# Second scan: convolution sums in PSUM, one slab rounded earlier, one copy left out

### What is the reference?

```python
qkv = jax.nn.silu(causal_depthwise_conv(qkv, conv_w))      # four taps
q, k = l2norm(q), l2norm(k)                                # heads repeated twice
...
a_low = jnp.where(strict, einsum('bhid,bhjd->bhij', kb, kc) * dmat, 0.0)
sol = triangular_solve(eye + a_low, rhs, lower=True, unit_diagonal=True)
u, w = sol[..., :dv], sol[..., dv:]
v_new = u - einsum('bhlk,bhkv->bhlv', w, state)
o = einsum('bhlk,bhkv->bhlv', qc * exp(gcum), state) + einsum('bhij,bhjv->bhiv', attn, v_new)
new_state = state * exp(g_last) + einsum('bhlk,bhlv->bhkv', k_dec, v_new)
...
o = rmsnorm_2(o, norm_w) * silu(z)
y_gdn = o @ w_gdn_up
```

### What does the change do?

The two convolution sums move from an SBUF buffer to PSUM banks 4 and 5. ScalarE rounds the next group's first slab ahead of the square of the output norm, and writes the next group's log decays (`logs`) after the outputs are placed, not between square and root. The copy of the first chunk's values into `R` goes; TensorE reads `vtok` itself for that chunk.

```diff
-        acc = c.sums[:, 0:2 * LAT].rearrange("p (j f) -> p j f", j=2)
+        acc = c.ps[:, 4:6, :]
...
-                            pe.wait_ge(r_ready, g * 4 + ch + 2)
-                            if ch == 0:
+                            if ch:
+                                pe.wait_ge(r_ready, g * 3 + ch + 1)
+                            else:
                                 pe.wait_ge(xy_ready, (g * 7 + 6) * 2 + 3)
                             for h in range(2):
-                                last = nc.tensor.matmul(c.ps[:, 1, h * P:(h + 1) * P], Y[:, ch, h, :], R_[:, h * P:(h + 1) * P], start=True, stop=True)
+                                last = nc.tensor.matmul(c.ps[:, 1, h * P:(h + 1) * P], Y[:, ch, h, :], R_[:, h * P:(h + 1) * P] if ch else vtok[:, 0, h * P:(h + 1) * P],
+                                                        start=True, stop=True)
...
+                    if more:
+                        m.rounds(act, ("z", i, 0))
                     act.wait_ge(o_ready, g * 4 + 5)
                     act.wait_ge(w_ready, g * 12 + 13)
                     nc.scalar.activation(flat(o_sq_), flat(o), ACT.Square).then_inc(o_sq, 1)
-                    if more:
-                        logs(g + 1)
                     act.wait_ge(gated, g + 2)
                     nc.scalar.activation(stat[:, 1, :], stat[:, 0, :], ACT.Sqrt, bias=c.eps, scale=1.0 / P).then_inc(root, 1)
                     if more:
                         take(i, 4)
-                        m.rounds(act, ("z", i, 0))
                         take(i, 5)
                         m.rounds(act, ("z", i, 1))
                     m.place(act, g, yt_full)
                     if more:
+                        logs(g + 1)
                         m.rounds(act, plan.late[i])
...
-                        else:
-                            nc.vector.tensor_copy(R_[:], vtok[:, 0, :]).then_inc(r_ready, 1)
-                            if x:
-                                m.move(dve, x, 1 if x[0] == "up" else 0)
+                        elif x:
+                            m.move(dve, x, 1 if x[0] == "up" else 0)
```

### What does the profiler show before the change?

How to read it: one execution, slowest core, us unless ns; L and a number is a source line. 1 busy time by engine, 2 the same in 40 slices (tenths; PEclk the granted TensorE clock), 3 DMA queues, 4 the chain that set the end, 5 groups by cost and what they waited for, 6 DMA issues and landing times. The chain is left out here.

```text
span 3722.0 us, 55722 instructions
## 1 busy us (share of the span) xinstructions
PE 3412.7 (92%) x22384; PEld 2885.6 (78%) x22384; DVE 2200.4 (59%) x3153; ACT 1305.0 (35%) x2142; POOL 1077.2 (29%) x458
## 2 busy tenths in 40 slices
PE   6988998999998978899999999999999998969998
PEld 4767887888887867788877888878877777748886
DVE  5668535655656586454464767754666676554334
ACT  4135433122122254332234555433343333333222
POOL 3220022222322210244423333333223323224442
PEclk8979999999998979999999999999999999979998
DMA  5430011322322600233322222221111111122221
GB/s 183 153 122 2 1 46 57 125 97 97 125 97 91 220 24 1 76 117 116 117 71 75 67 69 80 68 97 58 46 46 53 55 49 46 46 86 96 96 96 57
DMA packets 85645, 299.79 MB, mean 81 GB/s; under 512 B 13539, under 2 KB 14115, under 8 KB 84773
## 3 DMA queue, kind: packets, MB, share of 16 engines
q1 hardware_dynamic: 85124, 294.94, 23.4%
q10 hardware_dynamic: 288, 1.60, 0.1%
HBM read 292.30 MB, written 4.19 MB: 80 GB/s over the span
## 5 line engine op out<-in xcount | busy, mean ns | idle before, releaser
L278 POOL TENSOR_TENSOR mlp_slab_lo<-slab,mlp_slab_hi 128x1024 fp32r<-128x1024 f32 x144 | 361.8, 2515 | 481.7 <-ACT mlp_slab_hi L259 481.6
L278 POOL TENSOR_TENSOR slab_kept_lo<-slab,slab_kept_hi 128x1024 fp32r<-128x1024 f32 x105 | 260.7, 2483 | 745.3 <-ACT slab_kept_hi L259 745.1
L2084 DVE TENSOR_TENSOR mlp_hid_lo<-mlp_sq,mlp_hid_hi 128x512 fp32r<-128x512 f32 (+1 forms) x96 | 213.3, 2222 | 120.2 <-ACT mlp_hid_hi L2040 119.7
L259 ACT ACTIVATE mlp_slab_hi<-slab 128x1024 fp32r<-128x1024 f32 x144 | 151.7, 1057 | 372.5 <-PE banks L152 323.9
L150 PE MATMUL banks<-mlp_hid_hi,mlp_slab_hi 128*128 128x512 f32 (+1 forms) x768 | 279.6, 364 | 0.0
L151 PE MATMUL banks<-mlp_hid_lo,mlp_slab_hi 128*128 128x512 f32 (+1 forms) x768 | 278.8, 363 | 0.0
L152 PE MATMUL banks<-mlp_hid_hi,mlp_slab_lo 128*128 128x512 f32 (+1 forms) x768 | 278.6, 363 | 0.0
L278 POOL TENSOR_TENSOR gdn_slab_lo<-slab,gdn_slab_hi 128x1024 fp32r<-128x1024 f32 x48 | 119.2, 2488 | 339.1 <-ACT gdn_slab_hi L259 338.7
L2081 DVE TENSOR_TENSOR mlp_sq<-mlp_tmp 128x512 f32<-128x512 f32 (+1 forms) x96 | 101.2, 1054 | 177.9 <-ACT mlp_tmp L2035 177.9
L151 PE MATMUL banks<-hT_mlp_lo,mlp_slab_hi 128*128 128x512 f32 (+1 forms) x576 | 205.2, 356 | 0.0
L150 PE MATMUL banks<-hT_mlp_hi,mlp_slab_hi 128*128 128x512 f32 (+1 forms) x576 | 205.2, 356 | 0.0
(11 more groups left out here) (589 smaller groups left out, 9667.9 us busy)
## 6 DMA issues: line engine op xcount, KB each, us to landing
slab<-in_s_mlp_dram SPq DMA_DIRECT2D x192, 512.0 KB, 3.5
slab<-in_s_ssm_dram SPq DMA_DIRECT2D x72, 512.0 KB, 3.4
slab<-in_s_gdn_dram SPq DMA_DIRECT2D x72, 512.0 KB, 3.3
proj_vec_slab<-in_s_vec_proj_dram SPq DMA_DIRECT2D x64, 512.0 KB, 3.5
mlp_vec_slab<-in_s_vec_mlp_dram SPq DMA_DIRECT2D x64, 512.0 KB, 3.6
slab<-in_s_in_dram SPq DMA_DIRECT2D x32, 512.0 KB, 4.6
slab<-in_s_out_dram SPq DMA_DIRECT2D x24, 512.0 KB, 4.4
slab<-in_s_mod_dram SPq DMA_DIRECT2D x16, 512.0 KB, 4.7
```

What stands on the lines that cost most here:

```text
L259: self.nc.scalar.activation(hi, self.raw[s][:], ACT.Copy).then_inc(self.rounded, 1)
L278: self.nc.gpsimd.tensor_tensor(pair.lo[:], self.raw[u % slots][:], pair.hi[:].bitcast(F32), ALU.subtract).then_inc(self.split, 1)
L2084: nc.vector.tensor_tensor(hid.lo[:, u, :], sq[:, u % 2, :], hid.hi[:, u, :].bitcast(F32), ALU.subtract).then_inc(hid_ready, 1)
```

### What were the times without the change?

| what | value |
|---|---|
| median of 3 runs | 3726.78 us |
| the profiled execution, its own time | 3723.88 us |
| its span | 3722.0 us |
| PE busy | 3412.7 us (92%) |
| DVE busy | 2200.4 us (59%) |
| ACT busy | 1305.0 us (35%) |
| POOL busy | 1077.2 us (29%) |
| granted TensorE clock, mean | 0.953 |

### What was expected?

The prediction took TensorE to bound the stretch and summed removed waits, 17.5 + 7.9 + 2 = 27.4 us, from 3726.8 to about 3699 us. It predicted 3700 us, with a range of 3691 to 3711 us.

### What happened to the run time?

The kernel now needs 1.2% less time.

The changed kernel takes 3680.59 us (median; 3679.34 to 3686.95) against 3727.54 us before: 47.0 us less, a ratio of 0.9877 with a 95% interval of 0.986 to 0.9894.

A forecast was written before the change was run, and what follows sets the result against it.

The forecast's parts named there:

- Only what shortens its own waits counts: For the profiled stretch: TensorE is busy nearly throughout and bounds it, so only shortening TensorE's own waits saves time.
- The slab's wait: At seven changes between groups: rounding the next slab earlier lets GpSimd split earlier, saving 2.5 us each, 17.5 us.
- The copy into R: Seven waits of TensorE for this copy go, and what it then still waits for is ready before: 7.9 us.
- The convolution sums in PSUM: VectorE's convolution taps, 1253 ns on average and 120.3 us in all, get shorter; counted at 2 us.
- most of that lies off TensorE's path: Of the shorter convolution taps: the wait for the triangular system's first factor is only 5.4 us, so 2 us counted.
- The log decays: Eight activations of 387 ns per group leave the path to the norm's root, needed two columns later; counted as nothing.
- The strongest way to a slower kernel: Decays late for their products, 3.1 us in each of eight groups, and rounding delays the norm: about 3744 us; slower 0.03.

### Why was the prediction wrong?

It forecast 3700 us, from a sum of 27.4 us in removed waits; 3680.59 us were measured, 47.0 us less than before, outside of the range of 3691 to 3711 us.

**The main cause of the gain** is TensorE's waits in the second scan: 27.7 us less idle time in the seven groups from the first output norm to the last, 17.9 us of it the wait for the next group's first slab. With the earlier rounding and the later log decays alone the kernel took 3700.17 us, 26.6 us of the 47. The rest of the gain is TensorE's busy time, 14.8 us less with the same matmuls in those groups; of that, a clock that no longer falls to half after the waits is the larger part.

**"Only what shortens its own waits counts"**, TensorE being busy nearly throughout. This step failed: it counted the removed waits and nothing else. It took TensorE's busy time as fixed, but a wait could also make the matmuls behind it slower. Before, each of the seven groups had a granted clock of 0.98 or 0.96; after, six have 1.00 and the last 0.98. A run that let the slab come as late as before and filled TensorE's wait for it with useless matmuls shows that the fall comes from the wait: on the kernel with only the sums moved to PSUM, groups of 88.0 us became 86.5 us at a clock of 1.00, and the kernel went from 3711.97 to 3706.4 us. A mean of 0.98 over 88 us is one stretch of some 3.4 us at half clock, and 0.96 over 91 us is two: eight such stretches in the traces before, one after. At the 1.2 to 1.5 us that a group lost to one, seven fewer are worth 8 to 11 us (an estimate from these numbers). Most of the remaining 4 to 6 us of the 14.8 went step by step with the waits. In groups at a clock of 1.00, TensorE's busy time was 81.2 to 81.4 us with the waits for the slab and for the copy, 81.1 to 81.2 without the slab's, 80.8 to 81.1 without both, and 80.6 to 80.9 in the changed kernel, some 0.6 us a group in all. Why a wait adds to the busy time is not shown; matmuls that start 0.23 us apart are recorded as 0.39 us long, so the last one ahead of a wait counts 0.16 us that the next would have covered, which may be a part of it.

**The slab's wait, counted at seven changes between groups by 2.5 us, 17.5 us.** The mechanism was right: GpSimd's split now begins 1.3 us ahead of the output norm's sum of the squares, where it began 5.8 us behind it, GpSimd had the time, and no wait for a slab is left between the groups. The worth was mis-sized: with ScalarE's new order alone the kernel gained 26.6 us, because half of the clock's falls went with the waits (four of the eight stretches were left) and TensorE's busy time in the groups fell by 9.0 us, even though part came back as a longer wait for VectorE ahead of the first level of the triangular system (6.8 us over the groups where it was 4.8).

**The copy into R, counted at 7.9 us.** This held. On top of the earlier rounding its removal took the kernel from 3700.17 to 3691.21 us, 9.0 us; the runs of each kernel scatter over 3 to 5 us, so the difference of 1 us says nothing.

**The convolution sums in PSUM, counted at 2 us.** Mis-sized. Alone they gave 14.8 us (3711.97 us), and on top of the rest 9.9 us in the groups. That "most of that lies off TensorE's path" held for the first two groups, which took 88 us with or without the move: VectorE only waited longer for the roots of the query and key norms. It didn't hold in two places. In the last group TensorE waited 4.02 us for a PSUM bank that VectorE empties only after two columns of the convolution; the profile put that wait down to "issue" and the prediction passed over it. With the sums in PSUM alone this wait was gone; in the changed kernel, where TensorE comes to the bank earlier, 2.95 us of it are back. And once the slab's wait is gone, TensorE comes to the first level earlier, and the slow convolution keeps it there: with all but the sums in PSUM (3691.21 us) it waited there 6.8 us over the groups, with them 3.7 us. A part of the 14.8 us was the clock: in two groups with the sums in PSUM alone it didn't fall, for a reason that no run shows.

**The log decays** were counted as nothing, and no wait for them shows. Their price in the way to a slower kernel, 8 x 0.387 = 3.1 us a group, was too high: consecutive activations overlap, and eight took 2.43 us. The strongest way to a slower kernel, that they come too late and that the rounding delays the norm, didn't happen: ScalarE rounds while it would have waited for the last output, and VectorE waits 1.13 us for the square ahead of its sum in both traces.

### What carries over to other kernels?

A wait of a nearly always busy TensorE can cost more than its length: look at the granted clock of the stretch behind it, and count the fall of the clock with the wait (here 1.2 to 1.5 us on a wait of 2.5 us, in five groups of seven). When the largest wait of a loop is taken away, ask which engine TensorE meets next; here a change of VectorE that alone bought nothing in some groups bought 0.9 us or more in each once the larger wait was gone. And open each wait that the profile puts down to "issue": here the code's own order of waits, and a VectorE move that ended 0.1 us before TensorE went on, told that it was a bank behind VectorE's queue.

### What did the hardware show that was not expected?

The clock of TensorE fell to half in groups in which TensorE was busy for 82.7 of 88.0 us. Before, it fell behind the slab wait of 2.5 us in five of the seven groups, in the other two at the first level of the triangular system, behind waits of 1.13 and 0.63 us (0.50 from 2913.3 to 2916.7 us), and in the last group once more, behind the bank's wait of 4.02 us (0.50 from 3159.0 to 3162.4 us). In the changed kernel, where no wait of six groups was over 0.63 us, it stayed at 1.00 through all six; the one fall left is in the last group, behind the bank's wait of 2.95 us. But a wait as long as those didn't always bring a fall: with ScalarE's new order alone, six groups waited 1.1 us ahead of the first level, and four of them stayed at 1.00. The Trainium skill ("TensorE: Matmul & The Clock Gate", section "What's actually happening") says that "the default state is throttled, and activity releases the throttle". The trace agrees in that the clock fell behind a wait and came back while matmuls ran: with only the sums in PSUM it was 0.51 from 2615.2 to 2618.6 us, behind a wait of 2.53 us, and from 2618.7 us on matmuls started 0.22 to 0.23 us apart again.

VectorE's time for one and the same instruction depended on where its sums lay and on what GpSimd did. Three taps of the convolution with two inputs in SBUF took 6.34 us while GpSimd split slabs, and 2.33 us in the next column, without a split beside it; with the sums in PSUM they took 2.34 us beside the same splits. The first product of a column took 2.45 us beside a split and 0.48 us without one; in PSUM it took 0.75 us in either case, so it is slower where nothing disturbs it and faster where GpSimd is busy. The Trainium skill ("SBUF — State Buffer", section "Who interferes with whom") says that a VectorE instruction with two SBUF inputs contends with a GpSimd instruction that reads SBUF, and one with at most one SBUF input outside the two-port modes doesn't. These rows agree: 6.34 us against 2.34 us beside GpSimd's splits.
